# Two requests' trunk on eight cores: an earlier attention entry, spread prompt ends, and a reordered opening and third pass

## The chip, the cores and the metric

The kernel runs on the 8 cores of one Trainium2 chip, four to a die. No core talks to another: each has one latent request and four prompts. The metric is device microseconds (us) of the slowest core. TensorE (PE), VectorE (DVE), ScalarE (ACT), GpSimd (POOL) and SyncE (SP) each run a program of their own.

## The reference

A trunk of two layers; each normalises x, modulates it by rows made from a conditioning vector, mixes, and adds the normalised result to x:

```python
h = rmsnorm(x, norm_pre[l]) * (1 + scale) + shift      # shift, scale, gate = silu(cond) @ w_ada[l] + b_ada[l]
x = x + gate * rmsnorm(mixer_l(h), norm_post[l])
# mixer_ap (layer 0): q_lat, kv_lat, k_pe, gate_a, pool_in, gate_b = split(h @ w_in)
mixed = concat([attend(q, keys, v) * silu(gate_a), multiscale_pool(pool_in) * silu(gate_b)])   # then @ w_out
# mixer_c (layer 1): u, v, gate = split(h @ w_in_c); u = gelu(u); v = layernorm(gelu(v))
sv = w_s @ v + b_s                                      # within chunks of 128 positions, 4 groups of channels
out = (u * sv * silu(gate)) @ w_out_c
```

A latent request has 4096 tokens of width 1024, four heads, and attends to its own keys and 256 cached ones; a prompt has 256 tokens and attends to itself.

## The kernel before

A core's tokens are cut into blocks of 512, each of four tiles of 128 rows: eight latent blocks (`NBL`) and two of prompts, so `NB` = 10. Each engine's order is written out by hand, in `sync_program`, `tensor_program`, `scalar_program`, `vector_program` and `gpsimd_program`; engines meet by semaphores alone. TensorE's results lie in PSUM in three banks of scores (`GRP` 0 to 2, in the profile `ps_A`, `ps_B`, `ps_C`) and a fourth, D. A bank is written again only when the engine that reads it has signalled.

**Opening (0 to 77 us).** The modulation of layer 0 is 32 row products on DVE (`gemv`, L1335 and L1339: a pair for each of 16 tiles `adas` of `w_ada`, each product written to `modc`, and counted by `s_ada`). Two rows of the condition, in banks A and B (L684), are their second operands. POOL loads the input weights `W_in` with DMAs of its own queue: 448 columns after 5 pairs (L1860), the 1024 columns of the gates in four parts after 10 (L1864). SP queues the `adas` tiles, then the inputs of the folding of the query weights (`uqT` to `piT`, L514 to L521), then tiles of X (L490).

**First pass (77 to 409 us).** For each block `stage` (L721) and the gates (L731), pool inputs and queries; POOL sums the pool windows (`pool_sums`, L1830), and DVE multiplies by the gate in `mix_b` (L1384, L1387). The attention inputs and the two kinds of mix (`mixA`, `mixB`) go to HBM, to `ma_d`, `mb_d`.

**Attention (409 to 1268 us).** 32 latent units (a block and a head) of 17 steps, and 8 prompt units of one step, placed after every fourth latent unit's second. Two steps make a round r; PE computes the scores of a round (L835, L845) ahead of the values of the one before (L897, L911). A unit's end has side products that go round the same three banks as scores (`line`, `side_group`): on DVE `o_copy` (L1507) and `den_split` (L1515, L1517) free bank D; PE's `den_sum` (L861, L862) fills a bank, which `o_norm` copies to `rc` (L1525), inverts (L1529) and multiplies (L1532); PE's `value_out` (L871) fills another, which `o_gate` reads (L1545). The tables `ends_at`, `split_at`, `sum_at` and `value_at` give the round of each. DVE also makes the modulation of layer 1 there, by 32 pairs of row products (`ada_at`).

**Third pass (1268 to 2107 us).** For each block PE runs 20 groups of 16 matmuls: four of `out_one` (L966, the first layer's output), `turn_x1` (L982, 32 transposes), `u_first` and `u_next` (L1003, L993), `v_rows` (L1019), `gate_c` (L993) and `out_two` (L1047), and 8 short `spatial` (L1035). A group takes the next of the three banks, by `fill_order`. DVE reads them: `x1_rows` (L1626, L1630), `x1_norm` (L1637), `even_fill2` (L1646, one half of the transposed rows; ACT's `odd_fill2` the other), `v_stats` (L1656 to L1659), `v_norm` (L1667), `gate_us` (L1677 reads a gate's bank, L1681), `mix_c` (L1689, L1695). Reciprocal roots come from POOL (`root_one`, `v_root`: L1771, L1773). `out_one` of block b+1 stands between the `v_rows` of block b, its `turn_x1` behind the last `gate_c` of b:

```python
gate_c(b, 3)
spatial(b, 2)
if more:
    turn_x1(b + 1)
spatial(b, 3)
if more:
    u_first(b + 1)
```

## Time and profile before

| | us |
|---|---|
| times of three runs | 2106.9, 2111.76, 2111.84 (median 2111.76) |
| the profiled execution: its own time | 2108.49 |
| its span, slowest core (core 6) | 2106.9 |
| spans of the eight cores | 2096.5 to 2106.9 |
| mean granted TensorE clock, by core | 0.968 to 0.971 |
| PE busy | 1907.4 (91%) |
| DVE busy | 1146.2 (54%) |
| ACT busy | 1020.9 (48%) |
| POOL busy | 343.8 (16%) |

A core's span is the time between its first and last instruction; the execution's own time lies 1.6 us above that of its slowest core. PE is the engine to follow: what it does not spend on matmuls at full clock, 200 us of the span, lies in its waits, and the row of a wait names what ended it. A granted clock of 1 is 2.4 GHz, 0.5 is 1.2 GHz.

### The profile page before, as it was taken

To read this page: it belongs to the slowest core of one execution; us is meant where nothing else is said; L and a number is where in the kernel's file an instruction comes from. 1 tells how busy PE (TensorE), PEld (TensorE's weight loads), DVE (VectorE), ACT (ScalarE), POOL (GpSimd) and SP (SyncE) were. 2 spreads that over 40 slices of the span, in tenths; PEclk is the share of its full clock that TensorE was granted. 3 is DMA by queue.
4 is the path that set the end of the run, shared out by engine and by line. 5 is a ranking of instruction groups with operands and counts; after the bars stand their busy time and mean duration, and the time that the engine had idled before them with its cause. 6 is when DMAs were issued, how large, how long until landed. Compare 5 with 4: busy or idle time off the path is not lost.

```text
span 2106.9 us, 31605 instructions; the slowest of 8 cores (2096.5 to 2106.9 us)
## 1 busy us (share of the span) xinstructions
PE 1907.4 (91%) x10353; PEld 799.4 (38%) x10353; DVE 1146.2 (54%) x1508; ACT 1020.9 (48%) x1350; POOL 343.8 (16%) x570
## 2 busy tenths in 40 slices
PE   1699999949999999999999997999999999999996
...
GB/s 254 170 128 142 140 158 98 89 130 63 124 89 102 67 98 96 58 16 38 6 38 9 6 49 83 21 80 26 95 80 21 101 80 21 100 81 21 80 41 40
DMA packets 61857, 165.32 MB, mean 78 GB/s; under 512 B 8450, under 2 KB 25986, under 8 KB 61442
## 3 DMA queue, kind: packets, MB, share of 16 engines
...
q10 hardware_dynamic: 2, 0.01, 0.0%
...
## 4 chain that ended last, share of the span: by engine, by line
PE 64%; DVE 15%; issue 8%; POOL 6%; DMA 3%; SPq 1%; ACT 1%; DVEq 1%; POOLq 0%; ACTq 0%
PE ps_D L897 11%; PE ps_A L731 5%; PE ps_B L731 5%; PE ps_D L911 4%; PE ps_A L835 3%; PE ps_B L835 3%; PE ps_C L835 3%; POOL sb_rt L1773 3%; PE ps_D L721 3%; PE ps_A L1047 2%; DVE sb_tmp L1626 2%; DVE sb_sg L1677 2%; PE ps_A L845 2%; PE ps_B L845 2%; PE ps_C L1047 2%
## 5 line engine op out<-in xcount | busy, mean ns | idle before, releaser
L897 PE MATMUL ps_D<-sb_P,sb_KR 128*128 128x512 bf16 x1104 | 292.1, 384 | 31.0 <-DVE sb_osb L1507 31.0
L1101 ACT ACTIVATE sb_P<-ps_A 128x1024 bf16<-128x1024 f32 x186 | 189.9, 1021 | 139.3 <-PE ps_A L845 137.5
L1101 ACT ACTIVATE sb_P<-ps_B 128x1024 bf16<-128x1024 f32 x185 | 188.9, 1021 | 96.5 <-PE ps_B L845 91.7
L1101 ACT ACTIVATE sb_P<-ps_C 128x1024 bf16<-128x1024 f32 x181 | 184.8, 1021 | 82.3 <-PE ps_C L845 80.0
L1771 POOL TENSOR_SCALAR sb_rt<-sb_ms 128x1 f32<-128x1 f32 x120 | 38.4, 320 | 884.0 <-ACT sb_sq L1102 815.5
L897 PEld LDWEIGHTS ps_D<-sb_P,sb_KR 128*128 128x128 bf16 x1104 | 90.7, 98 | 161.3 <-issue 92.0
L1529 DVE RECIPROCAL sb_rc<-sb_rc 128x512 f32<-128x512 f32 x40 | 134.1, 3353 | 6.7 <-DVE sb_rc L1525 6.5
L731 PE MATMUL ps_A<-sb_hT,sb_W_in 128*128 128x512 bf16 x480 | 110.8, 385 | 13.8 <-DMA sb_W_in<-w_in_g 13.3
L835 PE MATMUL ps_A<-sb_QA,sb_KT 128*128 128x512 bf16 x372 | 111.9, 383 | 10.3 <-DVE sb_mixA L1545 5.1
L911 PE MATMUL ps_D<-sb_P,sb_ones 128*32 128x512 bf16 x1104 | 118.2, 390 | 0.2 <-DVE sb_den_lo L1517 0.2
L835 PE MATMUL ps_B<-sb_QA,sb_KT 128*128 128x512 bf16 x370 | 110.6, 380 | 8.1 <-DVE sb_mixA L1545 7.0
L1507 DVE COPY sb_osb<-ps_D 128x512 f32<-128x512 f32 x40 | 27.6, 690 | 165.6 <-PE ps_D L897 143.2
L835 PE MATMUL ps_C<-sb_QA,sb_KT 128*128 128x512 bf16 x362 | 108.1, 380 | 7.2 <-DVE sb_rc L1525 5.1
L731 PE MATMUL ps_B<-sb_hT,sb_W_in 128*128 128x512 bf16 x480 | 108.5, 379 | 0.0
L1773 POOL TENSOR_TENSOR sb_rt<-sb_rt,sb_mhalf 128x1 f32<-128x1 f32 x160 | 102.6, 641 | 23.7
L1689 DVE SCALAR_TENSOR_TENSOR sb_svt<-ps_D,sb_lngc,sb_R 128x512 f32<-128x512 f32 x80 | 59.7, 747 | 58.9 <-PE ps_D L1035 58.9
L1102 ACT ACTIVATE sb_sq3x<-sb_Y 128x1024 bf16<-128x1024 f32 x40 | 42.3, 1057 | 95.9 <-DVE sb_Y L1630 95.9
L993 PE MATMUL ps_C<-sb_h,sb_Wi 128*128 128x512 bf16 x384 | 86.8, 379 | 1.2 <-DVE sb_tmp L1626 1.2
L993 PE MATMUL ps_A<-sb_h,sb_Wi 128*128 128x512 bf16 x368 | 83.2, 379 | 1.0 <-DVE sb_tmp L1626 1.0
L993 PE MATMUL ps_B<-sb_h,sb_Wi 128*128 128x512 bf16 x368 | 83.2, 379 | 0.6 <-DVE sb_tmp L1626 0.6
L911 PEld LDWEIGHTS ps_D<-sb_P,sb_ones 128*32 128x32 bf16 x1104 | 30.2, 93 | 118.3 <-issue 118.3
L731 PEld LDWEIGHTS ps_A<-sb_hT,sb_W_in 128*128 128x128 bf16 x480 | 47.0, 99 | 69.7 <-issue 17.5
...
## 6 DMA issues: line engine op xcount, KB each, us to landing
...
```

The source lines that it names most:

```text
L721: ins = pe.matmul(Db[:, o0:o0 + 448], hT[b % 2][:, k, t * 128:(t + 1) * 128], W_in[:, k, 0:448], start=(k == 0), stop=(k == 7))
L731: ins = pe.matmul(bank[:, cc * 512:(cc + 1) * 512], W_in[:, k, w0_:w0_ + 128], hT[b % 2][:, k, :], start=(k == 0), stop=(k == 7))
L835: pe.matmul(S[:, half * 512:(half + 1) * 512], KT[:, 2 * d["pair"] + half, :], qa, start=True, stop=False)
L845: ins = pe.matmul(S[:, half * 512:(half + 1) * 512], KP[half * 64:(half + 1) * 64, d["pair"], :], QP[d["qs"]][half * 64:(half + 1) * 64, h ...
L897: ins = pe.matmul(Db[:, 0:512], KR[:, 2 * d["pair"] + half, :], pb[:, half * 512:(half + 1) * 512], start=(d["i"] == 0 and half == 0), sto ...
L911: ins = pe.matmul(Db[32 * j:32 * j + 32, 512:1024], ones32[:], P[m % 6][:, half * 512:(half + 1) * 512], start=(d["i"] <= 1), stop=fin, ti ...
L993: ins = pe.matmul(GRP[g][:, cc * 512:(cc + 1) * 512], Wi[:, k, w0_:w0_ + 128], h2[:, k, :], start=(k == 0), stop=(k == 7))
L1047: ins = pe.matmul(GRP[g][:, nb * 512:(nb + 1) * 512], us[:, k, t * 128:(t + 1) * 128], Wc[:, k, nb * 512:(nb + 1) * 512], start=(k == 0), ...
L1101: return act.activation(out=out, in_=in_, func=func, scale=scale, bias=bias)
L1529: v.reciprocal(out=rc[:], in_=rc[:]).then_inc(s_rc, 1)
L1689: v.scalar_tensor_tensor(out=svt[j % 2][:].rearrange("p (t n) -> p t n", t=4), in0=Db[:, (j % 2) * 512:(j % 2) * 512 + 512].rearrange("p ( ...
L1773: g.tensor_tensor(out=out, in0=out, in1=mhalf[:, 0:width], op=ALU.pow).then_inc(done, 1)
```

## The change

No operation is added or left out but semaphore waits; what is computed stays. Five groups of edits:

1. **Opening.** POOL issues the gates' weights after eight products (`s_ada` 8, was 10). SP waits for them (`s_wg` 64) ahead of `uqT` and all that it queues behind. DVE starts the first products of three tiles when bank A alone is there (`s_fq` 1), and goes on pair by pair when bank B is.
2. **Attention's entry.** On DVE `mix_b` of block 9 moves from ahead of the attention to behind `den_split` of the first unit. Waits for stores (`s_om`, `s_oa`, `s_op`) and for POOL's last signal go from there; two of them, and that for `crow` (`s_lc`), stand now ahead of the first product of layer 1. These products begin one unit later. On SP `load_q(1, ...)` moves behind the loads of `crow` and of the first three tiles of `w_ada`.
3. **Prompt ends.** A prompt's `den_sum` stands 6 rounds behind its own round (was 3), `value_out` 9 (was 6). The copy to `rc` is a function of its own, ahead of `den_split` where both stand in one round.
4. **Block 1's output groups.** `out_one(1, 0)` to `(1, 3)` move from between block 0's `v_rows` to ahead of `turn_x1(0)`. They read `MX1`, a tile in the place of `us`, loaded in the last rounds of the attention. `x1_rows(1, ...)` and `x1_norm(1, ...)` move along, on DVE.
5. **Third pass.** POOL's roots for `x1_rows` and `x1_norm` go ahead of those for `v_norm` of tiles 2 and 3; DVE takes the statistics of two tiles ahead of the first `v_norm`; `gate_us` is parted into `gate_sg` (reads the bank) and `gate_u`; `even_fill2` moves from behind `gate_us(b, 3)` to ahead of `gate_sg(b, 3)` and ahead of `gate_u(b, 3)`.

The diff, without declarations, ScalarE's order (it follows the same moves) and lines that only follow:

```diff
@@ -430,11 +432,11 @@
             split_at[r + 1] = d
-            sum_at[r + 2 if d["seq"] is None else r + 3] = d
-            value_at[r + 5 if d["seq"] is None else r + 6] = d
+            sum_at[r + 2 if d["seq"] is None else r + 6] = d
+            value_at[r + 5 if d["seq"] is None else r + 9] = d
         ada_at = {}
         for a in range(32):
-            ada_at[round_of[step_of[(a // 2 + 1, 10 + 4 * (a % 2))]]] = a
+            ada_at[round_of[step_of[(a // 2 + 2, 10 + 4 * (a % 2))]]] = a
         GROWS = (19, 20, 22, 23, 24, 26, 27, 28)
@@ -466,14 +468,14 @@
         bank_o, bank_u, bank_v, bank_g, bank_w, bank_t = {}, {}, {}, {}, {}, {}
-        fill_order = [(bank_o, t) for t in range(4)] + [(bank_t, i) for i in range(2)] + [(bank_u, i) for i in range(4)]
+        fill_order = [(bank_o, t) for t in range(8)] + [(bank_t, i) for i in range(2)] + [(bank_u, i) for i in range(4)]
         for b in range(NB):
...
                 fill_order.append((bank_v, 4 * b + t))
-                if t >= 1 and more:
+                if t >= 1 and more and b >= 1:
                     fill_order.append((bank_o, 4 * b + 3 + t))
-            if more:
+            if more and b >= 1:
                 fill_order.append((bank_o, 4 * b + 7))
@@ -511,6 +513,7 @@
             sp.dma_start(out=rk[0][:], in_=rk_d[0]).then_inc(s_rk[0], 16)
+            sp.wait_ge(s_wg, 64)
             sp.dma_start(out=uqT[:], in_=w_uqT).then_inc(s_fold, 16)
@@ -587,7 +590,6 @@
-            load_q(1, 1, 1)
@@ -599,6 +601,7 @@
+            load_q(1, 1, 1)
@@ -638,6 +641,9 @@
+                    sp.wait_ge(s_V, units[("p", 7)]["end"] + 1)
+                    sp.dma_start(out=MX1[:, 4:8, :], in_=mb_d[1]).then_inc(s_lt, 16)
+                    sp.dma_start(out=MX1[:, 0:4, :], in_=ma_d[1]).then_inc(s_lt, 16)
@@ -959,11 +964,14 @@
                 n = 4 * b + t
-                if t == 0:
-                    pe.wait_ge(s_mx, 32 * (b + 1))
+                if t == 0 and b == 1:
+                    pe.wait_ge(s_lt, 64)
+                elif t == 0:
+                    pe.wait_ge(s_mx, 32 * b if b >= 2 else 32)
+                mix = MX1 if b == 1 else MX
                 for nb in range(2):
                     for k in range(8):
-                        ins = pe.matmul(GRP[g][:, nb * 512:(nb + 1) * 512], MX[:, k, t * 128:(t + 1) * 128],
+                        ins = pe.matmul(GRP[g][:, nb * 512:(nb + 1) * 512], mix[:, k, t * 128:(t + 1) * 128],
                                         Wo[:, k, nb * 512:(nb + 1) * 512], start=(k == 0), stop=(k == 7))
@@ -1056,6 +1064,8 @@
             out_one(0, 3)
+            for t in range(4):
+                out_one(1, t)
             turn_x1(0)
@@ -1066,9 +1076,9 @@
                     v_rows(b, t)
-                    if t >= 1 and more:
+                    if t >= 1 and more and b >= 1:
                         out_one(b + 1, t - 1)
-                if more:
+                if more and b >= 1:
                     out_one(b + 1, 3)
@@ -1388,9 +1406,27 @@
+            def gemv_one(a, j):
+                if j == 0:
+                    hold()
+                elif a >= 1:
+                    v.wait_ge(s_ada, a)
+                ins = v.scalar_tensor_tensor(out=junk1[j][:], in0=adas[a % 8][:], scalar=1.0, in1=AB[j][:], op0=ALU.mult,
+                                             op1=ALU.mult, accum_out=modc[:, 0, 8 * (a % 2) + a // 2, j:j + 1])
+                if j == 0:
+                    link(ins)
+                else:
+                    ins.then_inc(s_ada, 1)
+
+            for a in range(3):
+                v.wait_ge(s_as[a], 16)
+                gemv_one(a, 0)
+            v.wait_ge(s_fq, 2)
...
-                v.wait_ge(s_as[a % 8], 16 * (a // 8 + 1))
-                gemv(a, adas[a % 8], (AB[0][:], AB[1][:]), junk1, 0, 8 * (a % 2) + a // 2, s_ada)
+                if a >= 3:
+                    v.wait_ge(s_as[a % 8], 16 * (a // 8 + 1))
+                    gemv_one(a, 0)
+                gemv_one(a, 1)
@@ -1493,13 +1529,9 @@
             mix_b(NB - 2)
-            mix_b(NB - 1)
-            v.wait_ge(s_om, 16 * NB)
+            v.wait_ge(s_xq, 4 * NB)
+            v.wait_ge(s_sq, NB)
             v.wait_ge(s_nk, 64)
-            v.wait_ge(s_oa, 16 * NB)
-            for i in range(2):
-                v.wait_ge(s_op[i], 16 * 5)
-            v.wait_ge(s_kte, NB)
 
@@ -1517,12 +1549,15 @@
-            def o_norm(d, g):
+            def rc_copy(d, g):
...
+
+            def o_norm(d):
+                u = d["u"]
@@ -1590,12 +1625,24 @@
 
-            v.wait_ge(s_lc, 16)
+            first_end = round_of[by_end[0]["end"]]
             for r in range(NR):
-                if r in split_at:
+                if r in sum_at and r in split_at:
+                    rc_copy(sum_at[r], side_group[("sum", r)])
                     den_split(split_at[r])
-                if r in sum_at:
-                    o_norm(sum_at[r], side_group[("sum", r)])
+                    o_norm(sum_at[r])
+                elif r in split_at:
+                    den_split(split_at[r])
+                elif r in sum_at:
+                    rc_copy(sum_at[r], side_group[("sum", r)])
+                    o_norm(sum_at[r])
+                if r == first_end + 1:
+                    mix_b(NB - 1)
+                if r in ada_at and ada_at[r] == 0:
+                    v.wait_ge(s_lc, 16)
+                    v.wait_ge(s_oa, 16 * NB)
+                    for i in range(2):
+                        v.wait_ge(s_op[i], 16 * 5)
                 if r in value_at:
@@ -1667,15 +1715,18 @@
-            def gate_us(b, i):
+            def gate_sg(b, i):
...
+                v.scalar_tensor_tensor(out=sg[:], in0=th[n % 2][:], scalar=1.0, in1=GRP[bank_g[n]][:], op0=ALU.add,
+                                       op1=ALU.mult).then_inc(s_gs, 1)
+
+            def gate_u(b, i):
+                n = 4 * b + i
...
-                v.scalar_tensor_tensor(out=sg[:], in0=th[n % 2][:], scalar=1.0, in1=GRP[bank_g[n]][:], op0=ALU.add,
-                                       op1=ALU.mult).then_inc(s_gs, 1)
@@ -1711,41 +1762,53 @@
                     x1_norm(0, t - 1)
+            x1_rows(1, 0)
             x1_norm(0, 3)
+            x1_rows(1, 1)
+            x1_rows(1, 2)
             even_fill2(0, 0)
+            x1_rows(1, 3)
             even_fill2(0, 2)
+            for t in range(4):
+                x1_norm(1, t)
             for b in range(NB):
                 more = b + 1 < NB
+                rows = more and b >= 1
                 v_stats(b, 0)
+                v_stats(b, 1)
                 v_norm(b, 0)
-                v_stats(b, 1)
                 v_norm(b, 1)
-                if more:
+                if rows:
                     x1_rows(b + 1, 0)
...
                 v_norm(b, 2)
-                if more:
+                if rows:
                     x1_rows(b + 1, 1)
                 v_stats(b, 3)
-                if more:
+                if rows:
                     x1_norm(b + 1, 0)
                 v_norm(b, 3)
-                if more:
+                if rows:
+                    x1_norm(b + 1, 1)
                     x1_rows(b + 1, 2)
-                    x1_norm(b + 1, 1)
                     x1_rows(b + 1, 3)
                     x1_norm(b + 1, 2)
-                gate_us(b, 0)
-                if more:
+                gate_sg(b, 0)
+                gate_u(b, 0)
+                if rows:
                     x1_norm(b + 1, 3)
-                gate_us(b, 1)
+                gate_sg(b, 1)
+                gate_u(b, 1)
                 mix_c(b, 0)
-                gate_us(b, 2)
+                gate_sg(b, 2)
+                gate_u(b, 2)
                 mix_c(b, 1)
-                gate_us(b, 3)
                 if more:
                     even_fill2(b + 1, 0)
+                gate_sg(b, 3)
+                if more:
                     even_fill2(b + 1, 2)
+                gate_u(b, 3)
                 for j in range(2, 8):
@@ -1859,7 +1922,7 @@
             root_x(0)
-            g.wait_ge(s_ada, 10)
+            g.wait_ge(s_ada, 8)
             for k in range(4):
@@ -1906,21 +1969,28 @@
+            root_one(0, 4, s_wq3, s_wr)
...
+            root_one(0, 5, s_wq3, s_wr)
+            root_one(0, 6, s_wq3, s_wr)
+            root_one(1, 4, s_x1q, s_x1r)
+            root_one(0, 7, s_wq3, s_wr)
+            for n in range(5, 8):
+                root_one(1, n, s_x1q, s_x1r)
...
-                more = b + 1 < NB
+                rows = 1 <= b and b + 1 < NB
...
-                if more:
+                if rows:
...
+                    root_one(1, m, s_x1q, s_x1r)
...
-                if more:
-                    root_one(1, m, s_x1q, s_x1r)
+                if rows:
...
+                    root_one(1, m + 1, s_x1q, s_x1r)
...
-                if more:
-                    root_one(1, m + 1, s_x1q, s_x1r)
+                if rows:
```

DVE at the attention's entry, before: the last rows of the first pass (L1384, L1387 are `mix_b` of block 9), then the first unit's end.

```order
L1384 SCALAR_TENSOR_TENSOR sb_pd_93<-sb_PB,sb_Ub_85 128x512
L1387 TENSOR_TENSOR sb_mixB<-sb_pd_93,sb_sgB_91 128x512
L1507 COPY sb_osb_152<-ps_D 128x512
L1515 CAST sb_den_hi<-ps_D 128x512
L1517 TENSOR_TENSOR sb_den_lo<-ps_D,sb_den_hi 128x512
L1525 COPY sb_rc<-ps_C 128x512
```

The same place of the changed kernel (L1402 and L1405 are `mix_b`, L1539 `o_copy`, L1557 the copy to `rc`):

```order
L1539 COPY sb_osb_152<-ps_D 128x512
L1547 CAST sb_den_hi<-ps_D 128x512
L1549 TENSOR_TENSOR sb_den_lo<-ps_D,sb_den_hi 128x512
L1402 SCALAR_TENSOR_TENSOR sb_pd_92<-sb_PA,sb_Ub_85 128x512
L1405 TENSOR_TENSOR sb_mixB<-sb_pd_92,sb_sgB_91 128x512
...
L1402 SCALAR_TENSOR_TENSOR sb_pd_93<-sb_PB,sb_Ub_85 128x512
L1405 TENSOR_TENSOR sb_mixB<-sb_pd_93,sb_sgB_91 128x512
L1557 COPY sb_rc<-ps_C 128x512
```

The eight rows of `mix_b` stand now between the freeing of bank D and the freeing of bank C.

DVE at the end of the first prompt unit, before (`o_norm` of the latent unit, then of the prompt, then both `o_gate`, then the products of layer 1):

```order
L1525 COPY sb_rc<-ps_A 128x512
L1529 RECIPROCAL sb_rc<-sb_rc 128x512
L1532 TENSOR_TENSOR sb_on_155<-sb_osb_153,sb_rc 128x512
L1525 COPY sb_rc<-ps_A 128x512
L1529 RECIPROCAL sb_rc<-sb_rc 128x512
L1532 TENSOR_TENSOR sb_on_154<-sb_osb_152,sb_rc 128x512
L1545 TENSOR_TENSOR sb_mixA_157<-ps_B,sb_SG_162 128x512
L1545 TENSOR_TENSOR sb_mixA_158<-ps_B,sb_SG_148 128x512
L1335 SCALAR_TENSOR_TENSOR sb_junk_138,sb_modc<-sb_adar_136,sb_crow 128x1024
```

And in the changed kernel (L1564 inverts, L1567 multiplies, L1580 is `o_gate`, L1353 and L1357 are the products of layer 1):

```order
L1564 RECIPROCAL sb_rc<-sb_rc 128x512
L1567 TENSOR_TENSOR sb_on_155<-sb_osb_153,sb_rc 128x512
L1580 TENSOR_TENSOR sb_mixA_157<-ps_B,sb_SG_162 128x512
L1557 COPY sb_rc<-ps_B 128x512
L1564 RECIPROCAL sb_rc<-sb_rc 128x512
L1567 TENSOR_TENSOR sb_on_154<-sb_osb_152,sb_rc 128x512
L1353 SCALAR_TENSOR_TENSOR sb_junk_138,sb_modc<-sb_adar_134,sb_crow 128x1024
...
L1357 SCALAR_TENSOR_TENSOR sb_junk_139,sb_modc<-sb_adar_135,sb_crow 128x1024
L1580 TENSOR_TENSOR sb_mixA_158<-ps_A,sb_SG_148 128x512
```

The latent unit's `o_gate` stands now ahead of the prompt's inversion; the prompt's own `o_gate` stands behind four products.

DVE at the last gates of a block of the third pass, before (L1677 and L1681 are `gate_us`, L1689 and L1695 `mix_c`, L1646 `even_fill2`):

```order
L1677 SCALAR_TENSOR_TENSOR sb_sg<-sb_th_182,ps_C 128x1024
L1681 TENSOR_TENSOR sb_us<-sb_sg,sb_uT 128x1024
L1689 SCALAR_TENSOR_TENSOR sb_svt_189<-ps_D,sb_lngc,sb_R 128x512
L1695 TENSOR_TENSOR sb_us<-sb_svt_189,sb_us 128x512
L1677 SCALAR_TENSOR_TENSOR sb_sg<-sb_th_183,ps_A 128x1024
L1681 TENSOR_TENSOR sb_us<-sb_sg,sb_uT 128x1024
L1646 TENSOR_SCALAR sb_h_176<-ps_B,sb_Gc,sb_modc 128x512 x2
L1646 TENSOR_SCALAR sb_h_176<-ps_C,sb_Gc,sb_modc 128x512 x2
```

And in the changed kernel (L1723 is `gate_sg`, L1732 `gate_u`, L1740 and L1746 `mix_c`, L1694 `even_fill2`):

```order
L1723 SCALAR_TENSOR_TENSOR sb_sg<-sb_th_183,ps_C 128x1024
L1732 TENSOR_TENSOR sb_us<-sb_sg,sb_uT 128x1024
L1740 SCALAR_TENSOR_TENSOR sb_svt_190<-ps_D,sb_lngc,sb_R 128x512
L1746 TENSOR_TENSOR sb_us<-sb_svt_190,sb_us 128x512
L1694 TENSOR_SCALAR sb_h_176<-ps_B,sb_Gc,sb_modc 128x512 x2
L1723 SCALAR_TENSOR_TENSOR sb_sg<-sb_th_184,ps_A 128x1024
L1694 TENSOR_SCALAR sb_h_176<-ps_C,sb_Gc,sb_modc 128x512 x2
L1732 TENSOR_TENSOR sb_us<-sb_sg,sb_uT 128x1024
```

The first fill has passed two operations of the last gate, the second one of them.

## Rows read from the trace of the kernel before

**Rows 1.** Busy times in stretches: PE, PEld, DVE, ACT, POOL; PE's granted clock; DMA.

```profile
77.00:411.00 334.00, 328.17 (x1887) 166.90 (x1887) 182.83 (x294) 184.95 (x366) 145.29 (x156) 0.99 0.44 127
1528.00:1608.00 80.00, 75.79 (x384) 35.48 (x384) 51.33 (x64) 28.23 (x40) 15.42 (x32) 0.97 0.21 66
```

**Rows 2.** Timeline of PE, opening: start, duration, engine, line, operation, [idle before <-releaser].

```profile
57.42 7.03 PE L721 MATMUL ps_D<-sb_W_in,sb_hT 128*128 128x448 bf16 x32
77.79 2.72 PE L731 MATMUL ps_A<-sb_hT,sb_W_in 128*128 128x512 bf16 x6 [13.34 <-DMA sb_W_in<-w_in_g]
```

**Rows 3.** Timeline of DVE and POOL, opening.

```profile
14.47 1.22 DVE L1335 SCALAR_TENSOR_TENSOR sb_junk<-sb_adas,ps_A 128x1024 bf16<-128x1024 f32 x1 [14.47 <-PE ps_B L684]
16.76 1.22 DVE L1335 SCALAR_TENSOR_TENSOR sb_junk<-sb_adas,ps_A 128x1024 bf16<-128x1024 f32 x1
37.95 3.25 POOL L1864 DMA_DIRECT2D sb_W_in<-w_in_g  x4 [8.97 <-DVE sb_junk L1339]
```

**Rows 4.** DMA queues from 50 to 70 us: packets, MB, share of 16 engines.

```profile
q0 software_dynamic: 781, 1.50, 51.6%
q1 hardware_dynamic: 782, 3.19, 51.4%
```

**Rows 5.** The same from 70 to 77.5 us.

```profile
q0 software_dynamic: 390, 0.41, 41.7%
```

**Rows 6.** Timeline of PE and DVE at the attention's entry.

```profile
470.43 1.87 PE L897 MATMUL ps_D<-sb_P,sb_KR 128*128 128x512 bf16 x4 [31.03 <-DVE sb_osb L1507]
477.03 0.59 PE L835 MATMUL ps_C<-sb_QA,sb_KT 128*128 128x512 bf16 x2
441.39 0.69 DVE L1384 SCALAR_TENSOR_TENSOR sb_pd<-sb_PA,sb_Ub 128x512 f32<-128x512 f32 x1 [14.55 <-POOL sb_ktmp L1856]
446.38 0.69 DVE L1387 TENSOR_TENSOR sb_mixB<-sb_pd,sb_sgB 128x512 bf16<-128x512 f32 x1
469.48 0.69 DVE L1507 COPY sb_osb<-ps_D 128x512 f32<-128x512 f32 x1 [22.41 <-DMA sb_crow<-sc_d]
```

**Rows 7.** PE's score line L835, 500 to 1265 us: idle ahead of it (us, times).

```profile
DVE sb_mixA L1545: 13.7, 8
DVE sb_rc L1525: 8.2, 8
```

**Rows 8.** Timeline of DVE at one prompt's end, and PE's wait for the table.

```profile
607.89 3.35 DVE L1529 RECIPROCAL sb_rc<-sb_rc 128x512 f32<-128x512 f32 x1 [0.17 <-DVE sb_rc L1525]
928.87 1.89 PE L879 MATMUL ps_C<-sb_wsF,sb_onesF 128*128 128x512 f32 x2 [2.04 <-DMA sb_wsF<-w_sT]
```

**Rows 9.** Timeline of PE, third pass: entry, the end of block 2, and the last `u_first`.

```profile
1300.68 1.86 PE L982 MATMUL ps_B<-sb_ident,sb_TB 128*128 128x128 bf16 x16 [11.65 <-DVE sb_TB L1637]
1304.05 3.85 PE L1003 MATMUL ps_A<-sb_h,sb_Wi 128*128 128x512 bf16 x16
1517.14 3.62 PE L993 MATMUL ps_C<-sb_h,sb_Wi 128*128 128x512 bf16 x16
1520.59 0.39 PE L1035 MATMUL ps_D<-sb_W_sT,sb_vh 128*128 128x128 bf16 x4
1528.08 6.12 PE L1003 MATMUL ps_C<-sb_h,sb_Wi 128*128 128x512 bf16 x16 [3.39 <-DVE sb_h L1646]
2008.99 6.31 PE L1003 MATMUL ps_C<-sb_h,sb_Wi 128*128 128x512 bf16 x16 [3.38 <-DVE sb_h L1646]
```

**Rows 10.** PE's line L1003, 1330 us to the end: idle ahead of it (us, times).

```profile
DVE sb_h L1646: 30.5, 9
```

**Rows 11.** Timeline of DVE in block 2: a wait for POOL's root, and the end of the gates.

```profile
1508.36 1.28 DVE L1626 SCALAR_TENSOR_TENSOR sb_tmp<-ps_A,sb_rt,sb_gP 128x1024 f32<-128x1024 f32 x1 [1.62 <-POOL sb_rt L1773]
1524.95 1.21 DVE L1677 SCALAR_TENSOR_TENSOR sb_sg<-sb_th,ps_C 128x1024 bf16<-128x1024 f32 x1
1526.95 0.99 DVE L1646 TENSOR_SCALAR sb_h<-ps_A,sb_Gc,sb_modc 128x512 bf16<-128x512 bf16 x2
1527.85 0.99 DVE L1646 TENSOR_SCALAR sb_h<-ps_B,sb_Gc,sb_modc 128x512 bf16<-128x512 bf16 x2
```

More of the change, by code:

```diff
@@ L1615, in vector_program @@
             den_split(by_end[-1])
-            o_norm(by_end[-1], side_group[("sum", NR)])
+            rc_copy(by_end[-1], side_group[("sum", NR)])
+            o_norm(by_end[-1])
             o_gate(by_end[-1], side_group[("value", NR)])
@@ L1713, in vector_program @@
                     x1_norm(0, t - 1)
+            x1_rows(1, 0)
             x1_norm(0, 3)
+            x1_rows(1, 1)
+            x1_rows(1, 2)
             even_fill2(0, 0)
+            x1_rows(1, 3)
             even_fill2(0, 2)
+            for t in range(4):
+                x1_norm(1, t)
             for b in range(NB):
                 more = b + 1 < NB
+                rows = more and b >= 1
                 v_stats(b, 0)
+                v_stats(b, 1)
                 v_norm(b, 0)
-                v_stats(b, 1)
                 v_norm(b, 1)
-                if more:
+                if rows:
                     x1_rows(b + 1, 0)
@@ L1914, in gpsimd_program @@
                 v_root(b, 1)
[L1915 removed]
+                if rows:
                     root_one(0, m, s_wq3, s_wr)
+                    root_one(1, m, s_x1q, s_x1r)
                 v_root(b, 2)
[L1918 to L1919 removed]
+                if rows:
                     root_one(0, m + 1, s_wq3, s_wr)
+                    root_one(1, m + 1, s_x1q, s_x1r)
                 v_root(b, 3)
[L1922 to L1923 removed]
+                if rows:
                     root_one(0, m + 2, s_wq3, s_wr)
```

21 lines of the change are left out of this document (13 added, 8 removed).

## The prediction

> **What bounds the kernel now.** I read the stretches first [rows 1]. In the first pass PE is busy 328 of 334 us at a granted clock of 0.99: nothing is to be had there. In a block of the third pass it is busy 75.8 of 80, though its 20 groups of 16 matmuls need less, as will be seen. What the change can win is PE's time without work, and that lies in four places, so I then read PE's rows at each and who ended the wait.
>
> The opening: PE's first gates start at 77.79, 13.34 us after the stage ended, and wait for a DMA of `W_in` [rows 2]. The attention's entry: PE stands 31.03 us for DVE's copy of bank D; that copy, due when the first unit's values end, runs at 469.48, since DVE's program first makes `mix_b` of block 9, which waits for POOL, and then sits 22.41 us until `crow` has landed [rows 6]. The prompts: PE's score line waits 8 times for `o_gate`, 13.7 us in all, and 8 times for the copy to `rc`, 8.2 us [rows 7]. The third pass: ahead of each later `u_first` PE waits 3.39 us for DVE's even fills, 9 times [rows 10], and after this wait the group takes 6.12 us, where a group at full clock takes 3.62 [rows 9]. So in each block the gap costs twice: as a wait, and by 2.5 us at the 1.2 GHz level after it.
>
> **The change, part by part.**
>
> *Opening.* POOL's four DMAs were issued at 37.95, behind the products' count. Two products pairs less are 2 x 2.29 = 4.6 us (a pair: 14.47 to 16.76 [rows 3]); the start on bank A pulls at most three products of 1.14 forward, 3.4 us. So they are issued some 7 us earlier, at 30 to 33. The larger part is what shares the engines: between 50 and 70 us POOL's queue q0 moved 1.50 MB, 0.075 a us, on half of the engines' time, while q1, which carries SP's loads, took the other half [rows 4]; from 50 to 77.5 q0 moved 1.91 MB [rows 4, 5]. With SP's later loads held back, q0 has up to 1.50 / 20 / 0.516 = 0.145 MB a us, and those 1.91 MB take 13 us. At 0.12, which I take since a queue alone need not fill the engines, they take 16. The columns ahead of them move with DVE's start, so what lay behind 50 begins at about 47: landed at 63. The stage itself ends at 64.45 [rows 2], or half a microsecond earlier as DVE starts earlier; so the gates start at about 64.5: **13 us** gained. Bounds: at the old 0.075 the data lands at 72.5, gain 5; at most 14. The loads that now wait behind (`uqT` to `piT`, and X tiles of block 1 behind them) are issued from 63 on and need some 14 us at 250 GB/s (4.69 MB in 20 us [rows 4]); their first use stands behind 4 gate groups of 3.5 us and ScalarE's part of the folding. I cost that at nothing; if the cover fails, a few microseconds of the 13 go back.
>
> *Entry.* Bank D's copy no longer stands behind `mix_b` or `crow`; it runs at about 438, when PE's values end, and `den_split` follows. Then `mix_b` of block 9 starts at 441.4, when POOL is done, and holds DVE for eight rows, until 447.1 [rows 6]; behind it stands the copy that frees bank C of the first `den_sum`. PE runs on and needs that bank for its next scores (in the old run at 477.03 [rows 6]): I place that at about 443.8, so it stands until 447.8, 4 us, and I add 1.7 for the clock after it. The place of 477.03 is then reached at 449.5: **27.5 us** gained. Bounds: 25 if the clock stays low longer or the stores of the mixes delay `load_q`, which SP now queues behind `crow` and three tiles; 30 if PE hardly stands.
>
> *Prompt ends.* In the old order a prompt's inversion (3.35 us [rows 8]) and its copies stood ahead of the latent unit's `o_gate`, whose bank PE wants for scores. Now the latent's `o_gate` comes first and the copy to `rc` ahead of `den_split`; both waits, 1.02 and 1.7 a prompt, should go. But the prompt's own `o_gate` now stands behind the whole of its `o_norm` and, in the first four prompts, behind four products of layer 1 of 1.14 us each; PE's bank waits for it instead. Following DVE row by row I find a new stall of about 2.1 us in each of those four, so 0.65 a prompt is won there; the fifth prompt, which had the table's wait of 2.04 too [rows 8], keeps 3.8 of 6.6; two more keep 2.0; the last is free. Together 2.6 + 2.8 + 1.4 + 2.7 = **9.5 us**. Bounds: 3, if the products sit there in full, to 14, where half of the new stalls are hidden by the two other banks.
>
> *Third pass, entry.* PE stood 11.65 us for `x1_norm` of block 0 [rows 9]; four groups of block 1 (13.8 us at 3.45, the step from 1517.14 to 1520.59) now stand there. The transposes come only behind them, and DVE has four `x1_rows` more in between: I find `u_first(0)` some 5.1 us later. Block 0 loses these four groups, 13.8, and most of its gap, as all blocks, 3.4 less: 17.2 shorter. Net **12.1 us**.
>
> *Third pass, blocks.* From 1528.08 to 2008.99 are six blocks, 80.15 us each [rows 9]. Twenty groups of 3.45 are 69.0; six of the eight `spatial` outside the gap 1.3; from the end of the last gate group (1520.59) to `u_first` 7.5; 2.5 for the lower clock: 80.3. Only the last two can change. DVE's last gates run at 1524.95 with the fills behind, at 1526.95 and 1527.85 [rows 11], and DVE is late because its `x1_rows` wait 1.62 us each for POOL's roots [rows 11]. With roots first, three such waits go, and the fills pass two and one operations of the last gate (1.21 + 0.6, or 0.6). I then find the second fill at about 3 us behind the end of the last gate group: gap 3.2, of which 1.0 to 1.2 is idle, and, as I take it, no fall of the clock. A block is then 69.0 + 1.3 + 3.2 and 0.4 of small waits, 73.9: 6.3 less, eight times **50 us**, and 2.7 for the last `u_first` (6.31 to 3.62). Third pass: 65. Bounds: 40, if gaps keep two idle microseconds and a low clock after half of them, to 70. PE busy in these blocks is work at its length; DVE's 51 of 80 [rows 1] leaves it free enough at 74.
>
> Sum: 13 + 27.5 + 9.5 + 65 = 115. The profiled execution took 2108.5 by its own time (1.6 above the span), so **1993 us**; that execution lies 3.3 under the median of the runs shown, and I make no correction. All lower bounds together, 73, would give 2035, all upper ones, 128, 1980.
>
> **A rule against it.** In the first pass, PE dense on all eight cores, the clock of this core was 0.99 [rows 1], so dense work alone does not lower it here. The Trainium skill (TensorE: Matmul & The Clock Gate, Part 1) says that a peak-current limiter takes a die to 13/16 of its clock once three of its cores run dense matmuls. By that page a denser third pass would run slower; the trace so far disagrees.
>
> **Rivals.**
>
> *The clock still falls.* A shorter gap of transposes and waits may still be followed by the 1.2 GHz level in each block. For: it falls after each gap now; transposes count among its rows. Against: at the eight prompts' ends PE idles 1.0 and 1.7 us [rows 7], and in the attention as a whole the loss is small. Price: 2.4 x 9 = 21: 2014.
>
> *The gates' weights stay late.* If q0 does not speed up when SP's queue is quiet, the first term is 5: 2001. For: a queue's rate may be its own. Against: shares of 51.6 and 51.4 side by side [rows 4].
>
> *The prompts win nothing* (the change does not do what it says): the prompt's `o_gate` behind the products takes the place of the waits removed. Price 9.5: 2002.
>
> *Slower.* PE's power: denser gates and groups draw a die's granted clock down in the third pass. 690 us of dense matmuls at a mean f cost 690 x (0.97 / f - 1); at f = 0.83 that is 116 and all gain is gone; below, slower, at 0.81 near 2130. Against: 0.99 in the first pass at 98% busy [rows 1].
>
> **Chances.** Forecast 0.68; clock falls 0.15; late weights 0.07; prompts nothing 0.06; slower 0.03; 0.01 for no change. A measurement of this kernel tells about 0.3%, 6 us, from no change; every case but the last two is faster by more. The range takes in the first four cases, and stops short of all lower bounds at once: 1980 to 2030.
>
> **What would show it.** Right: gates at 64 to 66; a PE wait of 3 to 5 us near 445, for `sb_rc`, not for `sb_osb`; L1003 with idle about 1 us and 3.6 us long, blocks of 74. Wrong: gates still ending on `W_in`; L1003 still long; `ps` banks in the attention waiting for `sb_mixA` by more than 14 us; a granted clock below 0.9 in dense stretches.

## The result, and the profile after

The changed kernel took 2048.4 us, the median of four executions (2031.8 to 2152.9), against 2109.6 before: 0.968 of the time, 95% interval 0.962 to 0.974. It is faster, by half of the 115 us forecast; the time lies above the range. In some executions of either kernel a pair of cores, or a die, shows a lower granted clock for a while (below); six more executions of the changed kernel have a median of 2037.8 (ratio 0.966, 0.962 to 0.970), above the range as well.

In the profiled execution cores 6 and 7 are such a pair. The view of the cores (span, mean granted clock):

```profile
core 5: 2028.5 us, clock 0.982
core 6: 2048.1 us, clock 0.969
core 7: 2047.9 us, clock 0.970
```

The stretches of PE, DVE and so on, as in [rows 1]: the first row is core 6, the second core 5.

```profile
438.00:600.00 162.00, 159.30 (x771) 49.40 (x784) 75.73 (x91) 92.86 (x96) 3.84 (x7) 0.81 0.48 108
...
438.00:600.00 162.00, 158.18 (x917) 53.27 (x914) 87.24 (x105) 108.05 (x111) 4.37 (x8) 1.00 0.54 125
```

In the same 162 us core 6 does 771 matmuls and core 5 917. So I read the change on core 5, against core 5 of the kernel before (2106.7). Timeline of core 5, in order of time: POOL's DMAs, the first gates, DVE and PE at the attention's entry, the entry of the third pass, one of its blocks from its first statistics on.

```profile
31.11 2.95 POOL L1927 DMA_DIRECT2D sb_W_in<-w_in_g  x4 [4.41 <-DVE sb_junk L1414]
...
62.66 3.62 PE L736 MATMUL ps_A<-sb_hT,sb_W_in 128*128 128x512 bf16 x16
...
420.25 0.69 DVE L1539 COPY sb_osb<-ps_D 128x512 f32<-128x512 f32 x1 [10.98 <-PE ps_D L902]
...
423.81 0.69 DVE L1402 SCALAR_TENSOR_TENSOR sb_pd<-sb_PA,sb_Ub 128x512 f32<-128x512 f32 x1 [0.34 <-POOL sb_ktmp L1919]
...
430.24 1.01 PE L840 MATMUL ps_C<-sb_QA,sb_KT 128*128 128x512 bf16 x2 [3.83 <-DVE sb_rc L1557]
...
1252.00 1.05 PE L990 MATMUL ps_A<-sb_ident,sb_TB 128*128 128x128 bf16 x16 [1.62 <-DVE sb_tmp L1674]
1255.61 5.30 PE L1011 MATMUL ps_B<-sb_h,sb_Wi 128*128 128x512 bf16 x16 [2.55 <-DVE sb_tmp L1674]
...
1654.06 0.69 DVE L1704 BATCH_NORM_STATS2 sb_bst<-sb_vg 128x6 f32<-128x512 f32 x1
...
1668.06 0.81 DVE L1715 TENSOR_SCALAR sb_vh<-sb_vg,sb_bag,sb_rt 128x1024 bf16<-128x1024 f32 x1 [2.14 <-POOL sb_rt L1836]
1669.47 1.28 DVE L1674 SCALAR_TENSOR_TENSOR sb_tmp<-ps_B,sb_rt,sb_gP 128x1024 f32<-128x1024 f32 x1 [0.59 <-POOL sb_rt L1836]
...
1676.34 0.81 DVE L1715 TENSOR_SCALAR sb_vh<-sb_vg,sb_bag,sb_rt 128x1024 bf16<-128x1024 f32 x1 [1.95 <-POOL sb_rt L1836]
...
1684.70 1.21 DVE L1723 SCALAR_TENSOR_TENSOR sb_sg<-sb_th,ps_C 128x1024 bf16<-128x1024 f32 x1
...
1690.26 0.39 PE L1043 MATMUL ps_D<-sb_W_sT,sb_vh 128*128 128x128 bf16 x4
...
1695.31 1.22 DVE L1723 SCALAR_TENSOR_TENSOR sb_sg<-sb_th,ps_C 128x1024 bf16<-128x1024 f32 x1
1696.43 1.00 DVE L1694 TENSOR_SCALAR sb_h<-ps_B,sb_Gc,sb_modc 128x512 bf16<-128x512 bf16 x2
1696.78 5.17 PE L1011 MATMUL ps_C<-sb_h,sb_Wi 128*128 128x512 bf16 x16 [2.63 <-DVE sb_sg L1723]
```

The gates no longer wait for `W_in` (62.66; 77.79 in [rows 2]). On core 5 of the kernel before they began like this:

```profile
78.14 5.68 PE L731 MATMUL ps_A<-sb_hT,sb_W_in 128*128 128x512 bf16 x16 [13.99 <-DMA sb_W_in<-w_in_g]
```

POOL's queue of DMAs had most of the engines' time, 2.83 MB in the 22 us from 40 to 62, which is 0.129 MB a us (core 5 of the changed kernel: packets, MB, share of 16 engines):

```profile
q0 software_dynamic: 2096, 2.83, 87.6%
```

At the attention's entry the bank's copy runs as soon as PE is done with it, `mix_b` follows, and the 31.03 us of [rows 6] are 3.83, for `sb_rc`. At the entry of the third pass PE waits 1.62 and 2.55 us, where it stood 11.65 [rows 9]. In the block, though, PE still waits 2.63 us ahead of `u_first` (3.39 in [rows 9]), which still takes 5.17 us. The row names the last gate's `sb_sg`, that is, the release of bank C, which `u_first` takes; this last gate stands behind the first fill now, and in the kernel before it was the fill (`sb_h`) that ended the wait. DVE's `x1_rows` waits for POOL are short now, but `v_norm` (L1715) waits 2.14 and 1.95 us for POOL in their place.

By the starts of the same instructions on core 5, before and after, in us:

| stretch | forecast | measured | before, after |
|---|---|---|---|
| first score of the attention | 13 | 17.7 | 409.7, 392.0 |
| attention, to its last value | 37 | 37.4 | 859.5, 822.1 |
| to the first `u_first` | -5.1 | -6.0 | 35.5, 41.5 |
| block 0 | 17.2 | 15.0 | 62.5, 47.5 |
| eight further blocks | 50 | 12.0 | 641.6, 629.6 |
| from the last `u_first` to the end | 2.7 | 2.1 | 97.9, 95.8 |

One term is missing, that of the blocks: 1.5 us each, not 6.3. The profiled execution lies 56.7 us above the 1993 forecast; 38 of them are the blocks' and 19.6 the pair's.

### The profile page after: what moved, and what is told of

Read it like the earlier page. It is cut to its first block, busy times and chain, and to the rows that moved or that the text cites. A ratio compares the mean times of both kernels' runs of the same rounds, so it can differ in the third digit from the quotient of the medians.

```text
span 2048.1 us, 31417 instructions; the slowest of 8 cores (2023.2 to 2048.1 us)
## 1 busy us (share of the span) xinstructions
PE 1902.2 (93%) x10163; PEld 799.6 (39%) x10353; DVE 1147.0 (56%) x1508; ACT 1021.7 (50%) x1350; POOL 360.4 (18%) x570
## 4 chain that ended last, share of the span: by engine, by line
PE 71%; DVE 11%; issue 7%; POOL 6%; DMA 2%; ACT 2%; DVEq 0%; POOLq 0%; ACTq 0%; SPq 0%
PE ps_D L902 12%; PE ps_A L736 5%; PE ps_D L916 5%; PE ps_B L736 5%; PE ps_C L840 4%; PE ps_A L840 4%; PE ps_B L840 4%; POOL sb_rt L1836 3%; PE ps_D L726 3%; PE ps_A L1055 2%; PE ps_C L850 2%; PE ps_A L850 2%; PE ps_B L850 2%; PE ps_C L1055 2%; PE ps_B L1055 2%
## 5 line engine op out<-in xcount | busy, mean ns | idle before, releaser
L1111 ACT ACTIVATE sb_P<-ps_C 128x1024 bf16<-128x1024 f32 x185 | 188.9, 1021 | 102.8 <-PE ps_C L850 101.6
L1834 POOL TENSOR_SCALAR sb_rt<-sb_ms 128x1 f32<-128x1 f32 x120 | 47.2, 393 | 928.5 <-ACT sb_sq L1112 806.5
L1564 DVE RECIPROCAL sb_rc<-sb_rc 128x512 f32<-128x512 f32 x40 | 134.0, 3349 | 5.8 <-DVE sb_rc L1557 5.7
L840 PE MATMUL ps_C<-sb_QA,sb_KT 128*128 128x512 bf16 x361 | 112.2, 391 | 6.6 <-DVE sb_rc L1557 5.4
L1836 POOL TENSOR_TENSOR sb_rt<-sb_rt,sb_mhalf 128x1 f32<-128x1 f32 x160 | 109.5, 685 | 23.7
L736 PE MATMUL ps_A<-sb_hT,sb_W_in 128*128 128x512 bf16 x469 | 106.1, 379 | 1.2 <-ACT sb_W_in L1111 0.7
L1539 DVE COPY sb_osb<-ps_D 128x512 f32<-128x512 f32 x40 | 27.5, 688 | 136.3 <-PE ps_D L902 136.3
L1740 DVE SCALAR_TENSOR_TENSOR sb_svt<-ps_D,sb_lngc,sb_R 128x512 f32<-128x512 f32 x80 | 59.8, 748 | 47.6 <-PE ps_D L1043 47.6
L850 PE MATMUL ps_A<-sb_QP,sb_KP 64*128 64x512 bf16 x368 | 72.7, 392 | 0.6 <-issue 0.2
```

The lines of the kernel that those rows point to most:

```text
L736: ins = pe.matmul(bank[:, cc * 512:(cc + 1) * 512], W_in[:, k, w0_:w0_ + 128], hT[b % 2][:, k, :], start=(k == 0), stop=(k == 7))
L840: pe.matmul(S[:, half * 512:(half + 1) * 512], KT[:, 2 * d["pair"] + half, :], qa, start=True, stop=False)
L850: ins = pe.matmul(S[:, half * 512:(half + 1) * 512], KP[half * 64:(half + 1) * 64, d["pair"], :], QP[d["qs"]][half * 64:(half + 1) * 64, h ...
L1111: return act.activation(out=out, in_=in_, func=func, scale=scale, bias=bias)
L1564: v.reciprocal(out=rc[:], in_=rc[:]).then_inc(s_rc, 1)
L1740: v.scalar_tensor_tensor(out=svt[j % 2][:].rearrange("p (t n) -> p t n", t=4), in0=Db[:, (j % 2) * 512:(j % 2) * 512 + 512].rearrange("p ( ...
```

## Experiments

**Is the pair's lower clock the change's doing, and what is the entry worth?** `again` is the changed kernel. `entry_old` undoes part 2:

```diff
             mix_b(NB - 2)
+            mix_b(NB - 1)
+            v.wait_ge(s_om, 16 * NB)
...
+            v.wait_ge(s_lc, 16)
             for r in range(NR):
...
-                if r == first_end + 1:
-                    mix_b(NB - 1)
```

> The changed kernel once more, unchanged, timed in more rounds. Two theories for the 20 us by which cores 6 and 7 of its profile lie behind the other six (162 us at a granted clock of 0.8125 from 437.5 us on, and nothing of the kind in the kernel before). Theory E (entry): the change makes it likely, since all cores go from the first pass into the attention without the long idle stretch; then further executions show it too, at the same place, on a pair or on a whole die, and the times lie at 2032 where no pair has it, at 2047 to 2050 where one has, higher where a die has. Theory R (rare state of the chip): it was chance; then most executions lie at 2030 to 2034 and the eight spans within 10 us.

> The changed kernel with the attention's entry as before (mix_b of block 9 and the waits for stores and crow ahead of the attention, layer 1's products a unit earlier, load_q(1) in its old place on SP), all else kept. My term for the entry was 27.5 us, so 2032 + 27 = 2059 with no pair held down. Theory E: no stretch at 0.8125 in the attention in any execution, all eight spans within 12 us, so that it is only some 10 us slower than the changed kernel's usual time. Theory R: pairs are held down as often as in the changed kernel, and the difference is the full 27.

Measured: `again` 2037.8 us, one of its six executions with cores 6 and 7 some 20 us behind; the other five, 2035.5 to 2039.9, lie above the 2030 to 2034 expected of them, of which more below. `entry_old` 2064.8, PE waiting as in [rows 6]:

```profile
452.54 1.86 PE L902 MATMUL ps_D<-sb_P,sb_KR 128*128 128x512 bf16 x4 [31.22 <-DVE sb_osb L1543]
```

One of its six had a whole die held down (2278), and of the 11 executions of the kernel before taken beside these two had a pair about 20 us behind (2126.8 and 2127.5). So the lower clock comes to either kernel, and to the old entry too, which theory E did not expect. Whether it comes more often to the changed kernel (three of the four executions of the result, one of six here) these counts are too few to say. The entry is worth 27.0 us, 25 of them in the attention (848.6 and 823.7 us, medians of the eight cores).

**The blocks: POOL's roots and the fills.** `roots_old` undoes POOL's order of part 5 alone, `fills_old` puts both fills behind `gate_u`:

```diff
                     root_one(0, m, s_wq3, s_wr)
-                    root_one(1, m, s_x1q, s_x1r)
                 v_root(b, 2)
                 if rows:
+                    root_one(1, m, s_x1q, s_x1r)
                     root_one(0, m + 1, s_wq3, s_wr)
```

```diff
-                if more:
-                    even_fill2(b + 1, 0)
                 gate_sg(b, 3)
-                if more:
-                    even_fill2(b + 1, 2)
                 gate_u(b, 3)
+                if more:
+                    even_fill2(b + 1, 0)
+                    even_fill2(b + 1, 2)
```

> The changed kernel with POOL's roots in the old order within a block of the third pass (root for v_norm of tile 2 ahead of that for x1_norm 0, of tile 3 ahead of that for x1_norm 1). Theory Q (queue): roots by need win nothing, because POOL's queue then stands behind ScalarE's square of x1 and the waits move from x1_rows to v_norm (2.14 and 1.95 us in a block of the changed kernel); then a block takes 78.5 to 79.5 here too, against 78.7. Theory N (need): the new order is worth what I forecast and something else eats it; then a block is 82 or more here.

> The changed kernel with both even fills behind gate_u 3, as before. If the split of the gate and the fills' places are what brought a block from 80.2 to 78.7, it is back at 79.8 to 80.5 here and the wait ahead of u_first is 3.4 us, for sb_h; if they won nothing, 78.7 stays.

Measured on core 0, blocks 1 to 8 from `u_first` to `u_first`: 78.7 us in `again`, 79.0 in `roots_old`, 80.0 in `fills_old` (one execution each of the last two, 2043.5 and 2050.6 us). DVE's rows of one block of `roots_old`:

```profile
1661.47 0.81 DVE L1715 TENSOR_SCALAR sb_vh<-sb_vg,sb_bag,sb_rt 128x1024 bf16<-128x1024 f32 x1 [0.97 <-POOL sb_rt L1836]
1663.25 1.28 DVE L1674 SCALAR_TENSOR_TENSOR sb_tmp<-ps_C,sb_rt,sb_gP 128x1024 f32<-128x1024 f32 x1 [0.97 <-POOL sb_rt L1836]
...
1668.72 0.81 DVE L1715 TENSOR_SCALAR sb_vh<-sb_vg,sb_bag,sb_rt 128x1024 bf16<-128x1024 f32 x1 [1.27 <-POOL sb_rt L1836]
1671.15 1.28 DVE L1674 SCALAR_TENSOR_TENSOR sb_tmp<-ps_B,sb_rt,sb_gP 128x1024 f32<-128x1024 f32 x1 [1.62 <-POOL sb_rt L1836]
...
1677.03 0.81 DVE L1715 TENSOR_SCALAR sb_vh<-sb_vg,sb_bag,sb_rt 128x1024 bf16<-128x1024 f32 x1 [0.97 <-POOL sb_rt L1836]
1678.37 0.75 DVE L1685 TENSOR_SCALAR sb_TB<-sb_Y,sb_rt 128x1024 bf16<-128x1024 f32 x1 [0.53 <-POOL sb_rt L1836]
1679.72 1.28 DVE L1674 SCALAR_TENSOR_TENSOR sb_tmp<-ps_A,sb_rt,sb_gP 128x1024 f32<-128x1024 f32 x1 [0.59 <-POOL sb_rt L1836]
...
1685.72 0.75 DVE L1685 TENSOR_SCALAR sb_TB<-sb_Y,sb_rt 128x1024 bf16<-128x1024 f32 x1 [0.53 <-POOL sb_rt L1836]
```

From the block's first statistics to the first gate, DVE's waits for POOL come to 7.45 us here; in the changed kernel's block to 7.35 (the 2.14, 0.59 and 1.95 above, and four shorter ones). Roots by need moved waits from `x1_rows` to `v_norm` and took none away. In block 2 of the kernel before (core 6) the same waits come to 8.71 us; those of `x1_rows` are 0.59, 1.62 and the 1.62 of [rows 11], and the fourth has none:

```profile
1484.19 0.69 DVE L1656 BATCH_NORM_STATS2 sb_bst<-sb_vg 128x6 f32<-128x512 f32 x1
...
1492.14 1.28 DVE L1626 SCALAR_TENSOR_TENSOR sb_tmp<-ps_C,sb_rt,sb_gP 128x1024 f32<-128x1024 f32 x1 [0.59 <-POOL sb_rt L1773]
...
1500.04 1.28 DVE L1626 SCALAR_TENSOR_TENSOR sb_tmp<-ps_B,sb_rt,sb_gP 128x1024 f32<-128x1024 f32 x1 [1.62 <-POOL sb_rt L1773]
...
1514.88 1.21 DVE L1677 SCALAR_TENSOR_TENSOR sb_sg<-sb_th,ps_C 128x1024 bf16<-128x1024 f32 x1
```

So 1.4 us of waiting for POOL went, and 0.88 came back as a wait of the second statistics for ScalarE: DVE reaches the first gate 30.7 us after the first statistics before (1484.19 to 1514.88) and 30.6 after (1654.06 to 1684.70). POOL's rows of the changed kernel's block show what holds `v_norm` up, a root for `x1_norm` (its square sum comes from ScalarE) ahead of the root for `v_norm` (from `sb_bag`):

```profile
1665.93 0.22 POOL L1834 TENSOR_SCALAR sb_rt<-sb_ms 128x1 f32<-128x1 f32 x1 [4.37 <-ACT sb_sq3x L1112]
...
1666.95 0.22 POOL L1834 TENSOR_SCALAR sb_rt<-sb_bag 128x1 f32<-128x1 f32 x1
```

The fills' places are worth 1.3 us a block, nearly all that was gained there. In `fills_old` PE's line of `u_first` waits (us, times; 25.1 for the gate in `roots_old`):

```profile
  DVE sb_h L1694: 32.6, 9
```

**Can the orders give what the forecast expected?** `order_new` has PE's order unchanged and new ones on DVE, POOL and ScalarE. POOL's, and of DVE's the first moves:

```diff
                 v_root(b, 0)
-                v_root(b, 1)
                 if rows:
                     root_one(0, m, s_wq3, s_wr)
+                v_root(b, 1)
+                if rows:
+                    root_one(0, m + 1, s_wq3, s_wr)
                     root_one(1, m, s_x1q, s_x1r)
...
-                    root_one(0, m + 1, s_wq3, s_wr)
                     root_one(1, m + 1, s_x1q, s_x1r)
-                v_root(b, 3)
...
                 v_norm(b, 0)
-                v_norm(b, 1)
...
                 v_stats(b, 2)
-                v_norm(b, 2)
+                v_norm(b, 1)
                 if rows:
                     x1_rows(b + 1, 1)
+                v_norm(b, 2)
                 v_stats(b, 3)
```

> The changed kernel with other orders of DVE, POOL and ScalarE within a block of the third pass, worked out by following each engine's queue: x1_rows 0 ahead of v_norm 1, the statistics of tiles 2 and 3 each one place earlier, POOL's output roots ahead of the roots that wait for ScalarE, mix_c between the gates, both fills behind the last gate_sg. PE's order is unchanged. Theory Q: with POOL's queue no longer standing, DVE reaches the first gate 3 us earlier and the wait ahead of u_first falls from 2.6 to about 1.3 us: a block of 75 to 76.5, 20 to 28 us off the whole. Rival B (bank): u_first waits for the bank of the last gate, which the last gate_sg frees, and that waits for PE and ScalarE, not for DVE: a block stays above 78.

Measured: 2009.2 us, ratio to the kernel before 0.952 (0.948 to 0.957); blocks of 75.2. Timeline of core 0 in one block:

```profile
1667.71 1.22 DVE L1726 SCALAR_TENSOR_TENSOR sb_sg<-sb_th,ps_C 128x1024 bf16<-128x1024 f32 x1
...
1675.30 0.39 PE L1043 MATMUL ps_D<-sb_W_sT,sb_vh 128*128 128x128 bf16 x4
1677.12 1.05 PE L990 MATMUL ps_A<-sb_ident,sb_TB 128*128 128x128 bf16 x16 [1.44 <-DVE sb_TB L1688]
...
1677.69 1.22 DVE L1726 SCALAR_TENSOR_TENSOR sb_sg<-sb_th,ps_C 128x1024 bf16<-128x1024 f32 x1
...
1680.17 3.40 PE L1011 MATMUL ps_C<-sb_h,sb_Wi 128*128 128x512 bf16 x15 [0.88 <-DVE sb_h L1697]
```

DVE is at the first gate 7.6 us ahead of the end of PE's last gate group (1675.30); in the changed kernel it was 5.6. `u_first` then starts 4.9 us behind that end (6.5), and it runs at 3.4 us for 15 records: with PE's idle time cut into 1.44 and 0.88 the granted clock does not fall. Rival B of this run falls: the wait ends with the fill again, not with the bank, and the block is not above 78. Which of the three engines' orders brings how much no run tells apart; DVE's waits for POOL are still 6.1 us a block.

`turn_early` also changes PE's order; `gate_last` goes over the chunks of `h2` in its outer loop and signals after each two, and the fills wait for that signal:

```diff
                 gate_c(b, 2)
                 spatial(b, 1)
-                gate_c(b, 3)
-                spatial(b, 2)
                 if more:
                     turn_x1(b + 1)
+                gate_last(b)
+                spatial(b, 2)
                 spatial(b, 3)
```

> The changed kernel with PE's order in a block of the third pass changed too: turn_x1 of the next block stands ahead of the last gate group, that group goes over the eight chunks of h2 in its outer loop and signals after each two, and the even and odd fills overwrite a chunk as soon as it has been read; DVE, POOL and ScalarE have orders of their own to have x1_norm 3 ready some 4 us earlier. Theory Q (DVE's lateness by POOL's queue, and the gap as a consequence): if DVE can be early enough, the gap closes: a block of 73.5 to 74.5, no granted clock of 0.5 in it, some 10 us under the kernel order_new (2009). Rival D (DVE is full there): its 36 us of work between the statistics and the fills leave no room, PE then waits for x1_norm ahead of the transposes instead, and a block is 75 to 77.

Measured: 1996.1 us, 0.946 (0.945 to 0.948), blocks of 73.6, no granted clock of 0.5 in them. Timeline of PE on core 0: transposes, last gate group, `u_first` stand back to back.

```profile
1665.64 1.05 PE L992 MATMUL ps_C<-sb_ident,sb_TB 128*128 128x128 bf16 x16 [0.61 <-DVE sb_TB L1706]
1666.53 1.06 PE L992 MATMUL ps_A<-sb_ident,sb_TB 128*128 128x128 bf16 x16
1667.78 3.40 PE L1046 MATMUL ps_B<-sb_h,sb_Wi 128*128 128x512 bf16 x15 [0.20 <-issue]
1671.02 0.61 PE L1058 MATMUL ps_D<-sb_W_sT,sb_vh 128*128 128x128 bf16 x8
1671.46 3.62 PE L1013 MATMUL ps_C<-sb_h,sb_Wi 128*128 128x512 bf16 x16
```

Rival D falls: PE waits 0.61 us for `x1_norm` ahead of the transposes, so DVE has room for its work.

**The opening.** `fold_first` takes SP's new wait away:

```diff
-            sp.wait_ge(s_wg, 64)
             sp.dma_start(out=uqT[:], in_=w_uqT).then_inc(s_fold, 16)
```

> The changed kernel without SP's wait for the gates' weights, so that the inputs of the folding and the tiles of X go to the DMA engines beside them as before; POOL's earlier issue and DVE's earlier start stay. If the engines' time is what the gates' weights wanted (my step), they land near 72 to 76 and the first gates start there, against 61.2 to 63.6 in the changed kernel. If the earlier issue alone did it, the gates start below 66.

The first gates start at 76.74:

```profile
76.74 3.54 PE L735 MATMUL ps_A<-sb_hT,sb_W_in 128*128 128x512 bf16 x8 [13.11 <-DMA sb_W_in<-w_in_g]
```

Core 0 began at 77.5 before, and the whole takes 2048.6 us (one execution); the eight cores lie between 72.0 and 77.1 here, 72 to 76 were expected. The earlier issue and DVE's earlier start alone win 1.7 us in the mean of the cores; the transfers beside them held the weights back.

What is held back in their place is not always in time. In the profile of `again`, the same kernel as the changed one, seven of the eight cores wait 1.3 to 3.8 us for `sb_piT`, an input of the folding, and five of them then run at a granted clock of 0.5 for a while; in the profile of the changed kernel no core does. Core 5 of `again`:

```profile
82.70 7.56 PE L808 MATMUL ps_D<-sb_poolw,sb_piT 128*128 128x128 f32 x48 [3.83 <-DMA sb_piT<-w_piT]
```

The first score comes at 395.1 us there (median of the eight cores), at 391.3 in the changed kernel's profile and at 409.0 before.

**The prompts.** `prompts_old` and, on top of `order_new`, `value10`:

```diff
-            sum_at[r + 2 if d["seq"] is None else r + 6] = d
-            value_at[r + 5 if d["seq"] is None else r + 9] = d
+            sum_at[r + 2 if d["seq"] is None else r + 3] = d
+            value_at[r + 5 if d["seq"] is None else r + 6] = d
```

```diff
-            value_at[r + 5 if d["seq"] is None else r + 9] = d
+            value_at[r + 5 if d["seq"] is None else r + 10] = d
```

> The changed kernel with the prompts' den_sum and value_out 3 and 6 rounds behind the prompt's own round, as before; the copy to rc as a function of its own stays. My term for the prompts was 9.5 us: the attention (first score to last value, 822 to 825 us in the changed kernel) should take 831 to 834 here and the whole some 9 us more than 2037, with the waits for sb_mixA back at 13 to 14 us and those for sb_rc at 8. If the spread won nothing (the rival), both stay within 3 us.

> The kernel order_new with the prompts' value_out and o_gate one round later (10 rounds behind the prompt's own, not 9). My step on the prompts says that the stall left in each of the first prompts, 1.8 us for sb_mixA, is the prompt's o_gate behind its o_norm and four products of layer 1; a round later DVE is through with them. Then these waits (five of 1.8 us at most) go and the whole is 5 to 9 us under order_new's 2009. Rival: the wait is for the bank by PE's own order; then nothing changes, or the wait moves to another row.

`prompts_old`: 2042.1 us (the median without one execution of 2070.2), 4.3 above `again`; the attention, from the first score to the last value, takes 827.1 to 827.7 on the eight cores, 821.9 to 824.7 in `again`. The scores' waits (us, times) are those of [rows 7] for `sb_mixA`, and the row for `sb_rc` does not come back:

```profile
  DVE sb_mixA L1580: 13.8, 7
```

So the expectation missed here: the rounds are worth some 4 us, and the 8.2 us for `sb_rc` went without them. The row does not come back in `entry_old` either, where layer 1's products stand as before; what both keep of part 3 is the copy's place ahead of `den_split`. `value10`: 2003.2 us, some 6 under `order_new`; the waits of 1.76 us in the first prompts are gone, and eight short ones are left:

```profile
  DVE sb_mixA L1583: 4.9, 8
```

**Both.** `both` is `turn_early` with the edit of `value10`.

> turn_early and value10 together: the third pass with PE's transposes ahead of the last gate group, the prompts' o_gate a round later. The two touch different stretches, so their gains should add: 1996 - 6 = 1990 us.

Measured: 1989.4 us, 0.943 of the kernel before (0.941 to 0.944), 48 under `again`. It is the fastest version here.

## Why the forecast missed

- **Opening, 13.** Right in mechanism; 15.4 at the first gates (78.1 to 62.7 on core 5), since the weights came no later than the stage's end: POOL's queue moved 0.129 MB a us, where I had taken 0.12. Of the 2.3 more by the first score, 2.1 are a term that I had left out: the first group of gates took 5.68 us before, most of it at a granted clock of 0.5 after the long wait, and takes 3.62 now. The inputs that went behind I had costed at nothing. That held in the profiled execution and not in `again`, where waits for `sb_piT` leave 13.9 us of the gain by the first score. (Their rate of 250 GB/s was misread as well: 4.69 MB in 20 us are 235.)
- **Entry, 27.5.** Right: 27.0 by undoing it; the stall behind `mix_b` forecast at 4 us is 3.83.
- **Prompts, 9.5.** Right as a sum: `entry_old`, which keeps the new prompt ends, spends 848.6 us in the attention where the kernel before spent 857.1 (medians of the eight cores), 8.5 less; entry and prompts together won 37.4 on core 5. `value10` bears out the step on the new stall, the prompt's `o_gate` behind `o_norm` and four products, which I had at 2.1 us and which is 1.76. My text gave the copy's place and the rounds one price together; by difference the rounds hold some 4 of it, the copy's place the rest. Of the 6.6 us that I gave the fifth prompt, the rows name 4.8 (1.02, 1.7 and 2.04); the rest was not worked out.
- **Entry of the third pass, 12.1.** 9.0: `u_first(0)` 6.0 later, block 0 15.0 shorter.
- **Blocks, 50.** This is the step that failed: "With roots first, three such waits go". I had put them at 1.62 us each from one row; in the block read above, two are 1.62 and one is 0.59. And they did not go: DVE's waits for POOL fell from 8.7 to 7.4 us a block, most of that came back as a wait for ScalarE, and DVE reached the first gate 30.6 us after its first statistics instead of 30.7. POOL takes its roots in order, and a root for `x1_norm` waits for ScalarE's square of rows that DVE has only just made; put ahead of the root for `v_norm`, it holds that one up. I had counted the waits that the move removes and not what then stood behind the moved root in POOL's queue. With that, DVE came to the last gate as late as before, `u_first` stood 6.5 us behind the last gate group instead of 3.2, and the clock fell as before. I also had the second fill end PE's wait; it ended with the bank of the last gate, which the first fill now precedes. Of 6.3 us a block, the changed kernel brought 1.5; `order_new` brings 3.5 more with DVE earlier, 1.5 of it the clock, and `turn_early` another 1.6 by an order of PE that the forecast did not have. With PE's order as it was, no run reached the 73.9 forecast; the least is 75.2.
- **Rivals.** "The clock still falls" came true, but as a consequence of the unshortened wait, and not after a short one as the rival had it; alone, priced at 21, it would have given 2014. "The gates' weights stay late" and "the prompts win nothing" fell. The slower case did not come.
- **The rule against it.** I set the 0.99 of the first pass against the limiter of the Trainium skill (TensorE: Matmul & The Clock Gate, Part 1), which takes a die to 13/16 of its clock once three of its cores run dense matmuls. The profile after shows such a level, 0.81 for 162 us, on one pair of cores, while core 5 of the same die stood at 1.00. My sentence that the trace disagrees was too wide: it rested on one execution, and here the same dense work ran at both clocks.
